# Forty matmuls in five forms behind the last mean of TensorE's program

## The diff under test

Behind the feed-forward of the last layer TensorE waits until the second tile's mean of the last norm is there, and then runs five groups of eight matmuls. They write banks 4 and 5 and read `xh` and the first two weight slots as they were left. Nothing reads what they write, and the output does not depend on them.

- Eight with another stationary tile and another moving tile each time, each a sum by itself, 512 columns.
- Eight whose operands are the upper halves of the same 4-byte words taken as BF16 (every second 2-byte element), 512 columns, one sum.
- Eight with the same stationary tile, 512 columns, one sum.
- Eight with the same moving tile, 512 columns, one sum.
- Eight as the first in operands, 480 columns, one sum.

```diff
             ffn("f1", B_FFN1, "n4")
 
+            norm_wait(pe, "n5", "mean", 2)
+
+            def wide_of(tile, k):
+                return tile[:, 4 * (k % 2):4 * (k % 2) + 4, :].rearrange("p k c -> p (k c)")
+
+            def halves(tile, k, width):
+                return wide_of(tile, k).bitcast(BF16)[:, 1:2 * width:2]
+
+            for k in range(KT):
+                pe.matmul(bank[4][:, :], xh[:, k, 0:P], wide_of(wh[0], k), start=True, stop=True)
+            for k in range(KT):
+                pe.matmul(bank[5][:, :], halves(wh[1], k, P), halves(wh[0], k, 512), start=k == 0, stop=k == KT - 1)
+            for k in range(KT):
+                pe.matmul(bank[4][:, :], xh[:, 0, 0:P], wide_of(wh[0], k), start=k == 0, stop=k == KT - 1)
+            for k in range(KT):
+                pe.matmul(bank[5][:, :], xh[:, k, 0:P], wide_of(wh[0], 0), start=k == 0, stop=k == KT - 1)
+            for k in range(KT):
+                pe.matmul(bank[4][:, 0:480], xh[:, k, 0:P], wide_of(wh[0], k)[:, 0:480], start=k == 0, stop=k == KT - 1)
+
```

## What the kernel has to compute

```python
ffn = conv_ffn(x, ffn_w_in[layer], ffn_conv_w[layer], ffn_conv_b[layer], ffn_w_out[layer])
x = layer_norm(ALPHA * x + ffn, ln2_g[layer], ln2_b[layer])

def layer_norm(x, g, b):
    xf = x.astype(jnp.float32)
    mu = xf.mean(-1, keepdims=True)
    var = jnp.square(xf - mu).mean(-1, keepdims=True)
    return ((xf - mu) * lax.rsqrt(var + LN_EPS) * g + b).astype(x.dtype)
```

## Where the time went without the edit

| | us |
|---|---|
| time, median of 3 runs | 930.56 (929.76 to 930.56) |
| the profiled execution's own time | 931.1 |
| its span | 929.3 |
| TensorE matmul busy | 913.4 (98%) |
| VectorE busy | 653.4 (70%) |
| ScalarE busy | 523.0 (56%) |
| chain that ended last: share of TensorE | 94% |

### One profiled run, no edit

How to read it: one execution, slowest core, us unless ns; L and a number is a source line. 1 busy time by engine, 2 the same in 40 slices (tenths; PEclk the granted TensorE clock), 3 DMA queues, 4 the chain that set the end, 5 groups by cost and what they waited for, 6 DMA issues and landing times.

```text
span 929.3 us, 19570 instructions
## 1 busy us (share of the span) xinstructions
PE 913.4 (98%) x6980; PEld 835.8 (90%) x6982; DVE 653.4 (70%) x1279; ACT 523.0 (56%) x971; POOL 66.5 (7%) x117
## 2 busy tenths in 40 slices
PE   8999999999999998999999999999999999999996
PEld 6899999999999997777999999999997799999995
DVE  6766666666776777968786666667677887666666
ACT  6645555545544667755655555556665664555554
POOL 1100000000000005610000000001000100000000
PEclk9999999999999999999999999999999999999999
DMA  7655555556666973216466556565554556755551
GB/s 250 216 186 183 187 177 177 177 195 224 212 222 209 327 239 103 98 47 226 138 202 229 191 192 201 181 215 167 177 181 160 179 162 201 236 193 181 194 167 46
DMA packets 48380, 173.02 MB, mean 186 GB/s; under 512 B 6047, under 2 KB 6495, under 8 KB 48204
## 3 DMA queue, kind: packets, MB, share of 16 engines
q1 hardware_dynamic: 44732, 159.73, 51.2%
q0 software_dynamic: 3456, 12.61, 4.4%
q10 hardware_dynamic: 144, 0.04, 0.0%
HBM read 171.29 MB, written 1.07 MB: 185 GB/s over the span
## 4 chain that ended last, share of the span: by engine, by line
PE 94%; DVE 2%; ACT 2%; issue 1%; POOL 1%; DMA 0%; DVEq 0%; POOLq 0%; ACTq 0%
PE banks L1638 19%; PE banks L1639 19%; PE banks L1637 19%; PE ysum L1708 7%; PE ysum L1709 7%; PE ysum L1710 7%; PE banks L1759 2%; PE ysum L1766 1%; PE ysum L1773 1%; ACT sb_pr L535 1%; PE ysum L1822 1%; PE ysum L1828 1%; PE ysum L1825 1%; PE banks L1650 1%; PE banks L1655 1%; PE banks L1651 1%
## 5 line engine op out<-in xcount | busy, mean ns | idle before, releaser
L1638 PE MATMUL banks<-sb_xl,sb_wh 128*128 128x256 f32 x1360 | 378.0, 278 | 0.0
L1639 PE MATMUL banks<-sb_xh,sb_wl 128*128 128x256 f32 x1360 | 375.9, 276 | 0.0
L1637 PE MATMUL banks<-sb_xh,sb_wh 128*128 128x256 f32 x1332 | 370.5, 278 | 0.0
L943 DVE TENSOR_TENSOR sb_wl<-sb_raw,sb_wh 128x1024 fp32r<-128x1024 f32 x192 | 234.4, 1222 | 97.6 <-ACT sb_wh L490 96.6
L1638 PEld LDWEIGHTS banks<-sb_xl,sb_wh 128*128 128x128 f32 x1360 | 255.5, 188 | 0.0
L1639 PEld LDWEIGHTS banks<-sb_xh,sb_wl 128*128 128x128 f32 x1360 | 255.5, 188 | 0.0
L1637 PEld LDWEIGHTS banks<-sb_xh,sb_wh 128*128 128x128 f32 x1332 | 250.1, 188 | 4.9 <-issue 2.4
L490 ACT ACTIVATE sb_wh<-sb_raw 128x1024 fp32r<-128x1024 f32 x192 | 201.8, 1056 | 86.5 <-PE banks L1639 38.6
L1708 PE MATMUL ysum<-sb_wh,sb_mh 128*128 128x512 f32 x208 | 81.3, 391 | 0.0
L1709 PE MATMUL ysum<-sb_wl,sb_mh 128*128 128x512 f32 x208 | 81.1, 390 | 0.0
L1710 PE MATMUL ysum<-sb_wh,sb_ml 128*128 128x512 f32 x208 | 81.0, 390 | 0.0
(11 more groups left out here) (327 smaller groups left out, 1490.0 us busy)
## 6 DMA issues: line engine op xcount, KB each, us to landing
sb_raw<-in_stream SPq DMA_DIRECT2D x197, 512.0 KB, 3.3
sb_gates<-in_stream SPq DMA_DIRECT2D x63, 512.0 KB, 3.3
sb_t_dg<-in_stream SPq DMA_DIRECT2D x32, 512.0 KB, 4.1
sb_bias<-rel_rows POOLq DMA_DIRECT2D x12, 384.0 KB, 4.0
sb_bias<-in_alibi POOLq DMA_DIRECT2D x8, 256.0 KB, 3.0
sb_gb<-in_ln_g POOLq DMA_DIRECT2D x4, 512.0 KB, 4.4
sb_gb<-in_ln_b POOLq DMA_DIRECT2D x4, 512.0 KB, 6.2
sb_x_tok<-in_x SPq DMA_DIRECT2D x2, 512.0 KB, 4.6
```

What stands on the lines that cost most here:

```text
L943: dve.tensor_tensor(wl[slot][:, :, :], raw[home_of(b)][:, :, :], wh[slot][:, :, :].bitcast(F32), ALU.subtract).then_inc(split_l, 1)
L1637: pe.matmul(out, wh[slot][:, k, :], mov_h(k), start=k == 0, stop=False)
L1638: pe.matmul(out, wh[slot][:, k, :], mov_l(k), start=False, stop=False)
L1639: last = pe.matmul(out, wl[slot][:, k, :], mov_h(k), start=False, stop=k == KT - 1)
```

## A guess before measuring

The prediction took TensorE to end last, behind the old end set by the norm's output transfers. Forty matmuls from 923.2 end near 932.4, 3.1 us later: 930.56 + 3.1 = 933.7 us, range 932.8 to 935.2.

## Timing with the edit

Run time stayed within half a per cent, up by 0.36%.

The changed kernel takes 933.69 us (median of 5 runs, 932.56 to 934.85) against 930.56 us (929.76 to 930.82) before: ratio 1.0036, 95% interval 1.0026 to 1.0047, which is 2.4 to 4.4 us more. The profiled execution was the quickest of the five, 932.56 us with a span of 930.9 us; its tail, not its total, is to be compared with the kernel before.

A forecast was written before the change was run, and what follows sets the result against it.

The forecast's parts named there:

- What sets the end: Kernel tail: the norm's output transfers set the old end; TensorE would end near 932.4 us, 3.1 us behind it.
- The norm stays where it was: Last norm: the added matmuls touch neither its banks nor its tiles, so it ends when it did.
- The pace: Added matmuls: 0.228 us apiece for all 512-column forms, from the feed-forward rows, and 0.214 us for 480 columns.
- the sum: TensorE tail: first matmul at 923.2, 32 x 0.228 + 7 x 0.214 = 8.8 us, last one 0.37 to 0.39: end near 932.4.
- The strongest way out: Added matmuls: BF16 and repeated-operand forms take half of 0.228 us, saving 2.7 us, giving 931.0 us; 0.02 faster, 0.08 within 0.2%.
- The clock: TensorE's pause, 921.2 to 923.2 us: the clock should hold, having fallen only late in the old idle time.
- Half pace throughout: All forty added matmuls run at half the pace, time near 942.5 us; chance one in twenty.

## Afterwards

### Why the prediction was right

**What sets the end.** The main cause of the longer time is that TensorE now ends behind the output transfers, and only the part behind them counts. From the second mean to the end of the span it was 6.31 us before and 9.66 us with the change, 3.35 us more, with the chain on TensorE alone; the medians differ by 3.13 us. With the forty matmuls moved behind the first mean, so that they began about 2 us earlier, the time was 1.2 us above the kernel before; with 80 it was 12.4 us above it; with 16 behind the second mean, or 24 behind the first, all inside the old tail, the time was that of the kernel before (ratios 0.9994 and 0.9997, both intervals hold 1). One result falls out of line: 24 behind the second mean ended 0.53 us ahead of the end of the span in the profiled run, yet the median was 1.16 us above the kernel before. Its five runs with a mean clock of 1.00 had a median of 930.27 us against 929.98, and the other five, with 0.998, one of 931.99 (see the clock, below).

**The norm stays where it was.** The prediction said that the matmuls touch neither banks nor tiles of the norm and would not delay it. In the traces of the kernel before, of the changed one and of the five variants the first of the last two transfers is issued 3.46 or 3.47 us behind the start of the second mean's instruction.

**The pace.** The prediction took 0.228 us a matmul from the feed-forward rows for all 512-column forms, and 0.214 for 480 columns. The trace shows 1.83 / 8 = 0.229 for the same stationary tile, for the same moving tile and for BF16 halves, and 0.218 for 480; for another tile each time it is 1.83 / 8 as well where that group follows on other matmuls, in the second forty of the run with 80. From the end of the mean to the end of TensorE the sum gave 932.4 - 922.99 = 9.4 us; the trace has 930.66 - 921.24 = 9.42. The strongest way out, that BF16 or a repeated operand would halve the pace and leave 931.0 us, did not come.

The weight load was the one thing that the BF16 form made shorter, as these rows by line of the changed kernel show (durations in ns, min/median/max):

```profile
L2193 PEld LDWEIGHTS ysum<-sb_wh x8: 97/97/101, 923.3 to 924.6; 128*128 128x128 bf16 x8
```

```profile
L2195 PEld LDWEIGHTS ysum<-sb_wh,sb_xh x8: 187/188/188, 924.9 to 926.5; 128*128 128x128 f32 x8
```

97 ns against 188, and nothing gained, since a load of either length hides behind a matmul of 229 ns. The Trainium skill, "TensorE: Matmul & The Clock Gate", section "Weight-path perf modes — Fast Weight Load (FWL) and DoubleRow", says that 128 weights of a type other than FP32 are loaded the fast way, about twice as fast as measured there; this trace agrees in the ratio, 188 / 97 = 1.9, with every second 2-byte element as the source. Whether the fast way or something else about the type makes it, no run here tells.

**Where it was off, by little.** The first matmul was put one weight load (0.19 us) behind the mean; in the trace the first weight load and the first matmul both start 0.06 us behind it, 0.15 us sooner than the 923.2 of the sum, and the first group takes 2.11 us from its start to its end instead of 7 x 0.228 + 0.38 = 1.98, so the two errors nearly cancel. The sum also left out the 0.24 us between TensorE's last end and the end of the span. That makes the tail 3.35 us longer instead of 3.1; the medians, with a scatter of 2.3 us among the runs of the changed kernel, cannot tell the two apart. That the median of 933.69 us meets the 933.7 so closely is luck; the tail in the trace is the better test of the sum.

**The clock.** The prediction took the clock to hold, since before the change it fell only late in TensorE's idle time, and held half pace through all forty matmuls at one in twenty. In the profiled run it held: behind a pause of 1.84 us the matmuls ran at the 0.229 us of full clock, while the kernel before shows the fall to 0.50 only about 4.8 us behind its last matmul. Half pace throughout, 942.5 us, came in no run. But one of the changed kernel's five runs had a mean clock of 0.998 and took 934.85 us, 1.1 to 2.3 us more than the other four. With 80 matmuls it was one run of four, 944.54 us against 941.84 to 942.85; with 24 behind the second mean five of ten, 1.72 us longer in the median than the other five. All three kernels pause before the added matmuls. With 40 or 24 released by the first mean, without the pause, none of 21 runs read below 1.00; with the pause and 16 matmuls none of eleven did either, though on another chip than the runs with 24 and 80 behind the second mean. A fall of the clock brought on by the pause would fit most of this, but no trace of such a run was kept, and a mean of 1.00 can be the want of a record: where the clock fell, and why in some runs only, stays open.

### What to carry to other kernels

An engine that is idle in the tail has a budget: the time from its own last release to the end of the span, less what lies between its end and that of the span (here 6.3 us less 0.24). Work that fits in it cost nothing here, and work that does not fit cost only its excess, at the pace read from starts in the same trace; so count only what reaches behind the old end, not the sum of the durations. Leave a margin: with 24 matmuls that ended 0.53 us ahead of the end in one run, half of the runs took longer than any run of the kernel before, and just those had a mean clock below 1.00. Compare the mean clock of every run, not of the profiled one alone, before a difference of a microsecond is put down to the change, and see whether the page has a PEclk row before a 1.00 is believed. Check, too, where the chain view stops: if it ends well before the span, transfers set the end, though the chain names an engine.

### What the runs showed of the hardware

**The start varies from run to run by the clock.** Up to the last mean the changed program is the old one, yet its profiled execution reached that mean 1.75 us earlier (921.24 against 922.99). A piece of that is in the second group of five BF16 warm-up matmuls. Timeline of TensorE at the start, the kernel before and then the changed one:

```profile
2.30 2.31 PE L1783 MATMUL banks<-sb_zeros 128*128 128x512 bf16 x5 [2.30 <-POOL sb_t_b L386]
...
6.46 1.93 PE L1783 MATMUL ysum<-sb_zeros 128*128 128x512 bf16 x5
```

```profile
2.31 2.31 PE L1783 MATMUL banks<-sb_zeros 128*128 128x512 bf16 x5 [2.31 <-POOL sb_t_b L386]
...
6.45 1.24 PE L1783 MATMUL ysum<-sb_zeros 128*128 128x512 bf16 x5
```

The same five matmuls took 1.93 and 1.24 us, 0.69 apart, and 2.26 us with the forty matmuls released by the first mean. With about 0.38 us for the last one that is a pace of (1.24 - 0.38) / 4 = 0.215 us at the quick end, and of (2.31 - 0.63) / 4 = 0.42 us in the first group, where one matmul lasts up to 631 ns: about the two levels of the clock, reached at another moment from run to run. The clock column gives 1.00 in both stretches, but that is no reading: in the kernel before the record begins only at 7.86 us, within the second group, and in the changed kernel there is none. At the very start the durations tell more. Where the other 1.06 us of the 1.75 came from stays open.

**512 columns at two paces.** The warm-up's contiguous BF16 zeros ran at 0.215 us, the float32 tiles and the BF16 halves, which step over every second element, at 0.229. The Trainium skill, "TensorE: Matmul & The Clock Gate", section "Wait — 56ns, not 53.3ns?", gives 215.7 ns from start to start for 512 columns at full clock; the zeros agree, and the forms of this change are 6% slower than that. Whether the 4-byte step or the values make the difference no run here tells.
